# Attention values as four 64x64 TensorE tiles behind the scores' tiles, denominators summed by VectorE

## Chip, cores and metric

One Trainium2 chip, all 8 cores. Each core computes one sequence of the batch and takes no part in another's. The time is device microseconds of the slowest core. In each core TensorE multiplies matrices into eight PSUM banks, VectorE (DVE) and ScalarE (ACT) work on elements, GpSimd (POOL) and the SP queue mostly issue transfers.

## The reference

A decoder layer for `x` (8, 4096, 1024): a SwiGLU feed-forward (half step), then token mixing, then a second SwiGLU feed-forward and a last norm. Half the channels of the mixing are eight heads of causal attention with a decay, half are a short gated convolution:

```python
proj = h @ w_in                       # q, k, v, forget logits, conv channels
F = jnp.cumsum(log_f, axis=-1)
s = jnp.einsum('bhqd,bhkd->bhqk', qb, kb).astype(jnp.float32) * scale
s = s + F[:, :, q0:q1, None] - F[:, :, None, :q1]
s = jnp.where(kpos[None, :] <= qpos[:, None], s, -jnp.inf)
p = jax.nn.softmax(s, axis=-1)
out = jnp.einsum('bhqk,bhkd->bhqd', p.astype(v.dtype), vb)
...
y = rmsnorm(y.reshape(B, S, N_GROUPS, HEAD_DIM), g)   # per head
return y.reshape(B, S, MIX_WIDTH) @ w_out
```

The norm per head follows the softmax, so the kernel never divides by the denominator D: the norm of the undivided output with EPS times D squared in place of EPS gives the same.

## The kernel before

The sequence is cut into NB = 8 blocks of TB = 512 tokens, with channels on the partitions. First the first feed-forward runs for all blocks. Then, for i = 0 to 7, TensorE runs `in_proj(i)`, `attention(i)` and `out_proj(i)`; the second feed-forward of block i-1 (`ffn2`, a generator of 528 matmuls of 512 columns) is dealt out between the attention's matmuls of block i by `fill`: 468 over the steps and TAIL = 60 behind them. In block 7, REST = 70 of the 528 are left over and run behind `out_proj(7)`; the last feed-forward follows.

`attention(i)` has 4 (4i + 4) steps, one for each head pair `pr` and each key block `kb` of 128 keys. `qk(i, s)` (L433) multiplies keys by queries: two heads, each with 64 rows of the array, into two PSUM banks, side by side. In the four diagonal key blocks the columns shrink from 512 to 384, 256 and 128, and a mask is added by a matmul with the identity (L439). ScalarE takes the exponential of each of the two banks (`exps`, L779) into a bf16 tile `pt`. `pv(s)` (L557) multiplies values by `pt`, one matmul of 128 rows for each head: the stationary operand is 128 columns of `Vc` (64 value channels and ones columns, so that the denominator comes out as a row beside them). Scores use two buffers of two banks (`score_tile`) in block 0 and in blocks above EARLY = 4, otherwise one. Fillers use the banks 6 and 7, up to block 4 the four banks 2, 6, 3, 7.

Behind the last key block of a pair, VectorE scales the two output banks (`po_copy`, L1174), ScalarE squares them (L849, L850), TensorE sums the squares (`gn`, L567, L568; L571 for the convolution), ScalarE takes Ln and Exp (`gn_ln`, L763 to L769), VectorE scales into `yT` (`ga_scale` L1184, `gc_scale` L1057). Each of these is placed by hand at a step of the next pair. All engines run their own lists in order, and wait on semaphores.

## Time and profile before

| | |
|---|---|
| median of 3 runs | 3056.91 us (3054.62 to 3057.19) |
| profiled execution | 3056.82 us |
| its span (slowest core) | 3055.3 us |
| TensorE busy | 2889.6 us (95%) |
| ScalarE busy | 1487.1 us (49%) |
| VectorE busy | 1127.7 us (37%) |
| granted TensorE clock of the cores | 0.983 to 0.989 |

The profile shows one execution on the slowest core. A matmul's shown duration includes its way through the array, so the distance between starts, not the duration, is what a stream of them costs. In the order in time, rows of the same kind are merged with their count; weight loads (PEld) run beside matmuls (PE).

### The profile page before, as it was taken

The page shows a single profiled execution, that of the slowest core. Times are in us where ns is not written, and L with a number is a line of the kernel's source. Part 1 is how long each engine was busy: PE and PEld are TensorE (multiplying, and loading weights), DVE is VectorE, ACT ScalarE, POOL GpSimd, SP SyncE. Part 2 cuts the span into 40 slices and gives each one's busy share as a digit, 9 for nine tenths or more (in the row PEclk, how much of TensorE's full clock was granted, in tenths as well). Part 3 has the DMA queues.
Part 4 walks back from the last instruction along what each step waited for, and adds up shares of the span by engine and source line. Part 5 has one row for each costly group of instructions (what it writes and reads, how often), then busy time and mean ns, then how long its engine had stood idle before and what let it go on. Part 6 is the DMA issues. An engine that isn't in the chain of part 4 may idle for free.

```text
span 3055.3 us, 42942 instructions; the slowest of 8 cores (3040.8 to 3055.3 us)
## 1 busy us (share of the span) xinstructions
PE 2889.6 (95%) x13840; PEld 1247.5 (41%) x13840; DVE 1127.7 (37%) x1832; ACT 1487.1 (49%) x2483; POOL 180.2 (6%) x322
## 2 busy tenths in 40 slices
PE   3999899999999979999999999999999999999997
PEld 1444344444444434444343343344334333433343
DVE  4322443443443344344343243234224322521343
ACT  3202142423423454545546645665774777588631
POOL 1010211111110000000000000000000000000000
PEclk9999899999999979999999999999999999999998
DMA  9473968667666334354363354235226322621253
GB/s 267 79 137 98 214 142 210 146 155 202 139 157 162 113 116 150 111 173 146 100 189 120 95 154 148 85 100 191 76 76 188 102 78 73 190 64 61 84 179 117
DMA packets 109317, 411.44 MB, mean 135 GB/s; under 512 B 14192, under 2 KB 14192, under 8 KB 102384
## 3 DMA queue, kind: packets, MB, share of 16 engines
q1 hardware_dynamic: 85968, 294.37, 31.1%
q0 software_dynamic: 23136, 114.33, 17.0%
q8 instruction: 122, 2.00, 0.3%
q14 instruction: 91, 0.75, 0.1%
HBM read 404.99 MB, written 72.37 MB: 156 GB/s over the span
## 4 chain that ended last, share of the span: by engine, by line
PE 84%; ACT 5%; DMA 4%; issue 4%; DVE 3%; SPq 0%; POOL 0%; DVEq 0%; ACTq 0%; POOLq 0%
PE pb L511 19%; PE pb L359 16%; PE pb L523 10%; PE pb L379 8%; PE pb L557 8%; PE pb L433 5%; PE pb L494 5%; PE pb L604 4%; PE pb L466 3%; PE pb L454 2%; PE pb L347 2%; ACT pt L779 1%; DMA wsl<-sin 1%; DMA xb<-xc 1%; DMA ada_late<-ada 1%
## 5 line engine op out<-in xcount | busy, mean ns | idle before, releaser
L779 ACT ACTIVATE pt<-pb,biasT 128x512 bf16<-128x512 f32 (+3 forms) x1152 | 684.4, 649 | 343.9 <-PE pb L433 226.0
L511 PE MATMUL pb<-hF,wsl 128*128 128x512 bf16 x2816 | 725.4, 380 | 7.9 <-DVE sg L1148 4.9
L511 PEld LDWEIGHTS pb<-hF,wsl 128*128 128x128 bf16 x2816 | 258.8, 98 | 326.5 <-issue 62.8
L721 ACT ACTIVATE sl<-pb 128x512 bf16<-128x512 f32 x176 | 104.5, 594 | 542.0 <-PE pb L359 541.8
L557 PE MATMUL pb<-pt,Vc 128*128 128x512 bf16 (+3 forms) x1152 | 331.9, 366 | 26.6 <-DVE osb L1174 13.8
L359 PE MATMUL pb<-hT,W1g 128*128 128x512 bf16 x1408 | 339.4, 383 | 11.0 <-ACT hT L697 6.3
L523 PE MATMUL pb<-actT,wsl 128*128 128x512 bf16 x1408 | 343.7, 379 | 0.3 <-DVE actT L1156 0.3
L359 PE MATMUL pb<-hT,W1u 128*128 128x512 bf16 x1408 | 336.7, 382 | 0.0
L1148 DVE SCALAR_TENSOR_TENSOR sg<-th,pb 128x512 bf16<-128x512 f32 x176 | 121.0, 688 | 546.7 <-ACT th L838 497.4
L379 PE MATMUL pb<-actT,wd 128*128 128x512 bf16 x1192 | 264.5, 382 | 6.6 <-DVE actT L990 6.6
L433 PE MATMUL pb<-qT,KT 64*128 64x512 bf16 (+3 forms) x1152 | 215.5, 370 | 28.8 <-ACT nt L765 21.9
L990 DVE TENSOR_TENSOR actT<-pb,sl 128x512 bf16<-128x512 f32 x154 | 106.5, 692 | 357.8 <-PE pb L359 291.9
L670 ACT ACTIVATE sq<-xb 128x512 bf16<-128x512 f32 x256 | 145.7, 620 | 151.3 <-DMA xb<-xc 50.2
L359 PEld LDWEIGHTS pb<-hT,W1g 128*128 128x128 bf16 x1408 | 138.8, 99 | 180.7 <-issue 22.1
L359 PEld LDWEIGHTS pb<-hT,W1u 128*128 128x128 bf16 x1408 | 138.6, 98 | 168.3 <-issue 4.8
L523 PEld LDWEIGHTS pb<-actT,wsl 128*128 128x128 bf16 x1408 | 132.4, 98 | 156.3 <-issue 15.4
L1163 DVE SCALAR_TENSOR_TENSOR xb<-pb,gcol,xb 128x512 f32<-128x512 f32 x128 | 95.6, 750 | 258.8 <-PE pb L523 258.8
L379 PEld LDWEIGHTS pb<-actT,wd 128*128 128x128 bf16 x1192 | 117.2, 98 | 150.1 <-issue 12.7
L494 PE MATMUL pb<-hT,wsl 128*128 128x512 bf16 x768 | 172.3, 382 | 3.5 <-DMA wsl<-sin 3.4
L1156 DVE TENSOR_TENSOR actT<-pb,sg 128x512 bf16<-128x512 f32 x176 | 121.7, 691 | 142.8 <-PE pb L511 134.3
L433 PEld LDWEIGHTS pb<-qT,KT 64*128 64x128 bf16 x1152 | 56.4, 93 | 274.7 <-issue 274.5
L974 DVE SCALAR_TENSOR_TENSOR nt<-xb,acol,rs 128x512 f32<-128x512 f32 x192 | 135.8, 748 | 78.2 <-ACT rs L688 62.5
(135 smaller groups left out, 2296.5 us busy)
## 6 DMA issues: line engine op xcount, KB each, us to landing
wsl<-sin SPq DMA_DIRECT2D x88, 512.0 KB, 5.1
wsl<-s2g SPq DMA_DIRECT2D x88, 512.0 KB, 3.7
wsl<-s2u SPq DMA_DIRECT2D x88, 512.0 KB, 3.6
ada_late<-ada POOLq DMA_DIRECT2D x96, 256.0 KB, 7.8
wsl<-s2d SPq DMA_DIRECT2D x64, 384.0 KB, 3.1
wsl<-s2d SPq DMA_DIRECT2D x64, 320.0 KB, 2.9
wd<-s1d SPq DMA_DIRECT2D x48, 384.0 KB, 20.0
wsl<-sout SPq DMA_DIRECT2D x32, 512.0 KB, 4.3
```

What stands on the lines that cost most here:

```text
L359: mm = e.matmul(ps[:], W[:, fc, kc, :], hx[:, kc, :], start=(kc == 0), stop=(kc == 7))
L379: mm = e.matmul(ps[:], dv[:, j, :], act_tile(i, j), start=(j == 0), stop=(j == nf - 1))
L433: mm = e.matmul(both[half][:, n0:TB], KT[b0:b0 + 64, pr, kb * 128:(kb + 1) * 128], qT[b0:b0 + 64, pr, n0:TB], start=True, stop=(dq < 0))
L494: mm = e.matmul(ps[:], wv[:, kc, (cc % 2) * 128:(cc % 2 + 1) * 128], hT[:, kc, :], start=(kc == 0), stop=(kc == 7))
L511: mm = e.matmul(ps[:], wv[:, kc, (fc % 2) * 128:(fc % 2 + 1) * 128], hF[:, kc, :], start=(kc == 0), stop=(kc == 7))
L523: mm = e.matmul(ps[:], dv[:, j, :], actT[:, j, :], start=(j == 0), stop=(j == nf - 1))
L557: mm = e.matmul(po[:, n0:TB], Vc[:, kb, pr, c0:c0 + 128], pt[(2 * s + half) % 6][:, n0:TB], start=(kb == 0), stop=(kb == nkb - 1))
L604: mm = e.matmul(ps[:], wv[:, kc, (dc % 2) * 128:(dc % 2 + 1) * 128], yT[:, kc, :], start=(kc == 0), stop=(kc == 7))
L670: e.activation(sq[dc][:], xb[i % 2][:, dc, :], AF.Square).then_inc(a_sq, 1)
L779: e.activation(pt[(2 * s + half) % 6][:, n0:TB], ps[:, n0:TB], AF.Exp, bias=biasT[:, kb, h:h + 1], scale=0.125).then_inc(a_p, 1)
L974: e.scalar_tensor_tensor(nt[dc % 2][:], xb[i % 2][:, dc, :], acol[:, l * 8 + dc:l * 8 + dc + 1], r[:], ALU.mult, ALU.mult).then_inc(sem, 1)
L1156: e.tensor_tensor(actT[:, name[2] - f0, :], ps[:], sg2[n % 2][:], ALU.mult).then_inc(v_act2, 1)
```

## The change

Scores are computed as four tiles of 64 rows by 64 columns (head by half of the key block) in place of two of 64 by 128; masks likewise. Values are four tiles of 64x64 (half of the key block by head) in place of two full matmuls: each half of the keys has a PSUM bank of its own, with both heads in it, and VectorE adds the two banks when it copies. The values of step s now always follow the scores of step s+1 with no filler between. The denominators no longer come from ones columns: VectorE adds the `pt` tiles over the key blocks (`den_step`), and two matmuls per head pair (`den_sum`) sum over the partitions; VectorE scales and squares the result (`den_scale`), and the group norm takes it in by the matrix `we_b`. `pt` becomes 4 tiles for both heads in place of 6 for one; for i > 0 the first diagonal key block is done last. REST falls from 70 to 40. Four more constants are set.

```diff
@@ qk: scores and masks
-                for half in range(2):
-                    b0 = 64 * half
-                    mm = e.matmul(both[half][:, n0:TB], KT[b0:b0 + 64, pr, kb * 128:(kb + 1) * 128],
-                                  qT[b0:b0 + 64, pr, n0:TB], start=True, stop=(dq < 0))
+                for part in range(2):
+                    for half in range(2):
+                        b0, k0 = 64 * half, 64 * part
+                        mm = e.matmul(both[half][k0:k0 + 64, n0:TB],
+                                      KT[b0:b0 + 64, pr, kb * 128 + k0:kb * 128 + k0 + 64],
+                                      qT[b0:b0 + 64, pr, n0:TB], start=True, stop=(dq < 0))
...
+                            mm = e.matmul(both[half][k0:k0 + 64, n0:n0 + 128], ident_b[b0:b0 + 64, b0:b0 + 64],
+                                          mask_b[b0:b0 + 64, part, :], start=False, stop=True)
@@ pv: values
-                        mm = e.matmul(po[:, n0:TB], Vc[:, kb, pr, c0:c0 + 128], pt[(2 * s + half) % 6][:, n0:TB],
-                                      start=(kb == 0), stop=(kb == nkb - 1))
+                    pe.wait_ge(a_p, 2 * (step0(i) + s) + 2)
                     for half in range(2):
+                        for part in range(2):
+                            k0, c0, h0 = 64 * part, 66 * half, 64 * half
+                            mm = e.matmul(G.tile(("po", i, pr, part))[h0:h0 + 64, n0:TB],
+                                          Vc[k0:k0 + 64, kb, pr, c0:c0 + 64], pt[s % 4][k0:k0 + 64, half, n0:TB],
+                                          start=(j == 0), stop=(j == nkb - 1))
@@ denominators and group norm on TensorE
+                def den_sum(pr):
+                    pe.wait_ge(v_den, den_at[(i, (pr + 1) * nkb - 1)])
+                    bank = G.next(rings[-1]) if 0 < i <= EARLY else score_tile(i)
+                    ps = open_group(("D", i, pr), v_ds, 2 * (4 * i + pr) + 1, bank)
+                    e.matmul(ps[:], wa_b[:], dacc[:, 0, :], start=True, stop=False)
+                    mm = e.matmul(ps[:], wb_b[:], dacc[:, 1, :], start=False, stop=True)
...
-                    e.matmul(ps[:], wa_b[0:65, :], osq[0][0:65, :], start=True, stop=False)
-                    mm = e.matmul(ps[:], wb_b[:], osq[1][:], start=False, stop=True)
+                    e.matmul(ps[:], blk_b[:], osq[:], start=True, stop=False)
+                    mm = e.matmul(ps[:], we_b[:], dsc[:], start=False, stop=True)
@@ order of a step on TensorE
-                    if 0 < s < len(steps) - 1 and i > EARLY:
-                        qk(i, s + 1)
-                    fill(total * (2 * s + 1) // (2 * len(steps)), (i, s, 0))
-                    if 0 < s < len(steps) - 1 and i <= EARLY:
+                    if 0 < s < len(steps) - 1:
                         qk(i, s + 1)
                     pv(s)
-                    fill(total * (2 * s + 2) // (2 * len(steps)), (i, s, 1))
+                    fill(total * (s + 1) // len(steps), (i, s))
+                    if s >= nkb and s % nkb == 0:
+                        den_sum(s // nkb - 1)
                     if s >= nkb and s % nkb == 2:
                         gn(s // nkb - 1)
@@ exps on ScalarE waits for the reader of its tile
+                if s >= 4 or i > 0:
+                    act.wait_ge(v_den, pt_read(i, s - 4) if s >= 4 else pt_read(i - 1, 4 * nkb_of(i - 1) + s - 4))
@@ VectorE: output copy, denominators
+                for part, ps, dst in ((0, ps0, osb), (1, ps1, otmp)):
+                    e.tensor_tensor(dst[:].rearrange("p (a t) -> p a t", a=4), ps[:].rearrange("p (a t) -> p a t", a=4),
+                                    fsc[:, :, pr][:, :, None].broadcast_to([128, 4, 128]), ALU.mult).then_inc(v_po, 1)
+                dve.wait_ge(v_po, n + 2)
+                e.tensor_tensor(osb[:], osb[:], otmp[:], ALU.add).then_inc(v_po, 1)
...
+                if kb < 4 * i:
+                    part = psum2[j % 4 // 2]
+                    e.tensor_tensor(part[:], pt[(s - 1) % 4][:], new[:], ALU.add).then_inc(v_den, 1)
+                    if j % 4 == 3:
+                        dve.wait_ge(v_den, n + 1)
+                        if j == 3:
+                            e.tensor_tensor(den[:], psum2[0][:], psum2[1][:], ALU.add).then_inc(v_den, 1)
+                        else:
+                            e.tensor_tensor(psum2[0][:], psum2[0][:], psum2[1][:], ALU.add).then_inc(v_den, 1)
+                            dve.wait_ge(v_den, n + 2)
+                            e.tensor_tensor(den[:], den[:], psum2[0][:], ALU.add).then_inc(v_den, 1)
+                    return
+                if j == 0:
+                    e.tensor_copy(den[:], new[:]).then_inc(v_den, 1)
+                    return
+                if j < nkb - 1 or i == 0:
+                    e.tensor_tensor(den[:, :, n0:TB], den[:, :, n0:TB], new[:, :, n0:TB], ALU.add).then_inc(v_den, 1)
...
+                        e.tensor_tensor(dacc[:], den[:], new[:], ALU.add).then_inc(v_den, 1)
```

On VectorE, `den_step` stands first in each step, then the scalings and the output copy where the step has them, then the fillers' copies, then `den_scale`. Of the sums `psum2` is written in bf16 and `den` in f32.

## Rows read from the trace of the kernel before

**Rows 1.** The page: engines' busy time, share of the span, instructions.

```profile
PE 2889.6 (95%) x13840; PEld 1247.5 (41%) x13840; DVE 1127.7 (37%) x1832; ACT 1487.1 (49%) x2483; POOL 180.2 (6%) x322
```

**Rows 2.** Windows, attention of blocks 0 to 7: span; PE, PEld, DVE, ACT, POOL, clock.

```profile
1095.20:1131.70 36.50, 21.05 (x101) 7.71 (x100) 14.06 (x21) 24.28 (x51) 4.65 (x5) 0.67 0.16 58
1191.90:1338.20 146.30, 141.85 (x697) 60.86 (x695) 55.76 (x82) 68.42 (x116) 4.70 (x5) 1.00 0.41 129
1398.60:1560.30 161.70, 155.43 (x762) 64.47 (x760) 55.10 (x80) 88.81 (x148) 4.64 (x5) 1.00 0.37 115
1620.60:1799.30 178.70, 169.48 (x826) 67.48 (x823) 55.98 (x82) 108.57 (x180) 4.63 (x5) 1.00 0.34 107
1859.90:2051.90 192.00, 183.54 (x890) 71.30 (x889) 55.32 (x80) 128.04 (x212) 4.64 (x5) 1.00 0.31 98
2111.90:2318.30 206.40, 198.53 (x953) 73.95 (x952) 56.47 (x82) 147.32 (x244) 4.64 (x5) 1.00 0.30 92
2378.50:2601.30 222.80, 213.69 (x1018) 77.71 (x1018) 55.42 (x80) 167.28 (x276) 4.65 (x5) 0.99 0.27 84
2662.10:2888.40 226.30, 213.57 (x1012) 74.26 (x1012) 50.11 (x73) 187.26 (x308) 4.11 (x4) 0.99 0.22 68
```

**Rows 3.** Order in time, a step of block 7: start us, us, what.

```profile
2800.98 0.39 PE L433 MATMUL pb<-qT,KT 64*128 64x512 bf16 x2
...
2801.30 0.39 PE L523 MATMUL pb<-actT,wsl 128*128 128x512 bf16 x1
2801.46 1.26 ACT L779 ACTIVATE pt<-pb,biasT 128x512 bf16<-128x512 f32 x2 [0.24 <-PE pb L433]
2801.53 0.59 PE L557 MATMUL pb<-pt,Vc 128*128 128x512 bf16 x2
2801.96 0.59 PE L523 MATMUL pb<-actT,wsl 128*128 128x512 bf16 x2
2802.49 0.39 PE L433 MATMUL pb<-qT,KT 64*128 64x512 bf16 x2
```

**Rows 4.** Order in time, a diagonal step of block 2 with its masks.

```profile
1459.89 0.34 PE L433 MATMUL pb<-qT,KT 64*128 64x384 bf16 x2
...
1460.15 0.28 PE L439 MATMUL pb<-mask_b,ident_b 128*128 128x128 bf16 x2
...
1460.28 0.59 PE L557 MATMUL pb<-pt,Vc 128*128 128x512 bf16 x2
```

**Rows 5.** Order in time, block 7: weight loads of a score pair; a release.

```profile
2771.04 0.10 PEld L433 LDWEIGHTS pb<-qT,KT 64*128 64x128 bf16 x2 [0.42 <-issue]
...
2772.76 0.59 ACT L765 ACTIVATE nt<-pb 128x512 f32<-128x512 f32 x1
...
2773.50 0.39 PE L433 MATMUL pb<-qT,KT 64*128 64x512 bf16 x2 [0.88 <-ACT nt L765]
```

**Rows 6.** Groups by form, VectorE and ScalarE: busy us, mean ns; idle before.

```profile
L1057 DVE SCALAR_TENSOR_TENSOR yT<-gsrc,vecs_s,nt 128x512 bf16<-128x512 f32 x32 | 24.0, 751 | 1.0
...
L1139 DVE TENSOR_TENSOR gsrc<-gsrc,y 128x512 f32<-128x512 f32 x32 | 22.2, 693 | 5.5 <-DVE y L1134 5.5
...
L1174 DVE TENSOR_TENSOR osb<-pb,fsc 128x512 f32<-128x512 f32 x32 | 21.7, 677 | 0.0
...
L1108 DVE SCALAR_TENSOR_TENSOR biasT<-mid,Gall 128x256 f32<-128x256 f32 x1 | 0.4, 424 | 0.2 <-DVE fval L1104 0.2
...
L838 ACT ACTIVATE th<-pb 128x512 f32<-128x512 f32 x176 | 104.9, 596 | 88.6 <-PE pb L511 87.8
```

**Rows 7.** Order in time, start of the span.

```profile
6.99 0.15 POOL L1407 MEMSET wb_b<- 64x64 bf16 x1
...
10.09 0.49 DVE L927 TENSOR_SCALAR mod_acc<-ada_early,scol 128x512 f32<-128x512 f32 x1 [10.09 <-DMA ada_early<-adae]
```

**Rows 8.** Order in time, behind the last output projection.

```profile
2914.45 0.72 ACT L714 ACTIVATE hF<-nt,modc 128x512 bf16<-128x512 f32 x1 [0.22 <-DVE nt L974]
...
2918.93 6.42 PE L511 MATMUL pb<-hF,wsl 128*128 128x512 bf16 x29
```

More of the change, by code:

```diff
@@ L175, in build_program @@
                   [act1a[:, j, :] for j in range(10)] + [act1b[:, j, :] for j in range(2)]]
-        rs = [at(f"rs{k}", room(2048), [128, TB], F32) for k in range(2)]
+        o_rs = [room(2048) for k in range(2)]
+        rs = [at(f"rs{k}", o_rs[k], [128, TB], F32) for k in range(2)]
+        gnr = rs[0]
+        otmp = at("otmp", o_osb + 2048, [128, TB], F32)
+        psum2 = [at(f"psum2{k}", (o_osb + 2048, o_rs[1])[k], [128, 2, TB], BF16) for k in range(2)]
         ones_f = at("ones_f", room(512), [128, 128], F32)
@@ L252, in nkb_of, with key_blocks, den_ops, pt_read @@
             return 4 * i + 4
+        def key_blocks(i):
+            own = [4 * i, 4 * i + 1, 4 * i + 2, 4 * i + 3]
+            return own if i == 0 else list(range(4 * i)) + own[1:] + own[:1]
         def pair_steps(i):
-            return [(pr, kb) for pr in range(4) for kb in range(nkb_of(i))]
+            return [(pr, kb) for pr in range(4) for kb in key_blocks(i)]
         def step0(i):
             return sum(4 * nkb_of(j) for j in range(i))
+        def den_ops(i, j):
+            if i == 0:
+                return 2 if j == 3 else 1
+            if j >= 4 * i or j % 4 == 1:
+                return 1
+            return 0 if j % 2 == 0 else 2 if j == 3 else 3
+        den_at = {}
+        n_den = 0
+        for bi in range(NB):
+            for bs in range(4 * nkb_of(bi)):
+                n_den += den_ops(bi, bs % nkb_of(bi))
+                den_at[(bi, bs)] = n_den
+        def pt_read(i, s):
+            j = s % nkb_of(i)
+            return den_at[(i, s + 1)] if i > 0 and j < 4 * i and j % 2 == 0 else den_at[(i, s)]
         def norms_in_order():
@@ new lines, in pv @@
+                    pe.wait_ge(a_v, 4 * i + 4)
+                    pe.wait_ge(v_v, 4 * i + 4)
+                    pe.wait_ge(a_p, 2 * (step0(i) + s) + 2)
+                    for half in range(2):
+                        for part in range(2):
+                            k0, c0, h0 = 64 * part, 66 * half, 64 * half
+                            mm = e.matmul(G.tile(("po", i, pr, part))[h0:h0 + 64, n0:TB],
+                                          Vc[k0:k0 + 64, kb, pr, c0:c0 + 64], pt[s % 4][k0:k0 + 64, half, n0:TB],
+                                          start=(j == 0), stop=(j == nkb - 1))
+                            if j == nkb - 1 and half == 1:
+                                close_group(mm, ("po", i, pr, part))
@@ L1167, in po_copy @@
                 if pr > 0:
[L1168 to L1177 removed]
+                    dve.wait_ge(a_gsq, 4 * i + pr)
@@ L1179, in ga_scale @@
             def ga_scale(i, pr):
                 dve.wait_ge(a_grs, 4 * i + pr + 1)
[L1181 to L1186 removed]
+                dve.wait_ge(v_po, 12 * i + 3 * pr + 3)
```

187 lines of the change are left out of this document (113 added, 74 removed).

## Prediction

> **What bounds the kernel now.** The first view is the page's busy line: TensorE is busy for 95% of the span, no other engine for half of it [rows 1]. A change to TensorE's work therefore counts, unless the stage it lies in has another limit, so I cut the attention stage of each of the eight query blocks out by windows [rows 2]. Blocks 1 to 7 have TensorE busy for 94 to 97% of their time at full clock. Block 0 has no feed-forward work to fill in and is a chain with 14 us of VectorE in 36.5 us. ScalarE, which does the exponentials, grows from 68 of 146 us (block 1) to 187 of 226 us (block 7); in the late blocks it stands close behind.
>
> The third view is the order in time of one step (one head pair, one key block) in block 7 [rows 3]. A score pair starts at 2800.98 and the next instruction 0.32 us later; two value matmuls take 0.43 us, so one pass of 512 columns is 0.215 us. The pair itself is one pass side by side, so 0.10 us behind it is lost, and about 0.11 us is lost ahead of the next pair too (two filling matmuls from 2801.96 should end their issue at 2802.39, the pair starts at 2802.49). A step is 1.51 us: 0.215 scores, 0.21 loss around them, 0.43 values, three filling passes 0.65. ScalarE has 0.24 us free in it. That the sum closes shows that the step is bound by TensorE, not by a wait.
>
> **The change, part by part.** There are 16 i full steps in block i (448 in all) and 16 diagonal steps in each of 8 blocks, in which the columns shrink to 512, 384, 256 and 128, on average 0.625 of a pass.
>
> (a) Values as four 64x64 tiles. Four together should take one pass in place of two: 0.215 us a full step, 448 of them, 96.3 us. On the diagonal 0.135 us a step. The loss at the change of shape stays: filler, scores, values, filler has one entry and one exit, as before.
>
> (b) Masks. Two matmuls of 128 columns one behind the other took 0.13 us [rows 4]; four side by side take half, 0.06 less. With (a) 0.19 us for 112 diagonal steps of blocks 1 to 7: 21 us.
>
> (c) Denominators on TensorE. Two passes per head pair, 0.43 us, 28 pairs in blocks 1 to 7: plus 12 us. The group-norm matmuls keep their number.
>
> (d) Does the score quad cost more than the pair? The trace has no column tiles. The pair's two weight loads fill 0.10 us together where one has 0.09, at the same time as its matmuls [rows 5]; so nothing is the lower bound. The upper bound is that all extra loads stand one behind the other, which is the first rival. I take 0.03 us a step, near the pair, over some 400 steps that are not limited otherwise: plus 12 us. The value quad's loads have the score quad's pass to hide under. The rule that speaks against this stands in the Trainium skill, "TensorEngine Tiling (Array Packing)", Tile-to-Partition Mapping: column tiling switches the fast weight load off, and "TensorE: Matmul & The Clock Gate", LDWEIGHTS, gives the columns divided by 1.2 GHz, an estimate of 53 ns for 64 columns. Three such loads in a row would add 0.16 us a step, some 70 us over the steps of rival 1; the first page also says that tiles load and multiply independently, and by that nothing is added. No row here decides.
>
> (e) The place of the values. Before, filling matmuls stood between scores and values in the late blocks (blocks above 4); now values(s) follow scores(s+1) at once, so less time passes between scores(s) and values(s). Chain: scores start to first exponential 0.48 us, two exponentials 1.26 us [rows 3], from the end of a ScalarE instruction to the waiting TensorE instruction 0.15 us (2773.35 to 2773.50) [rows 5], value quad 0.215, loss 0.21, filler, and then scores(s+2). These are two steps, so a step is at least (2.31 + filler)/2, where TensorE's own work is 0.64 + filler. Filler is 428/128 passes in block 7 (0.72 us; the number left over falls from 70 to 40), 468/112 in block 6 (0.90), 468/96 in block 5 (1.05). Block 7: 1.51 by the chain against 1.36 by work, thus no gain on today's 1.51. Block 6: 1.60 against today's 1.75, a gain of 0.15 for 96 steps. Block 5: 1.68 either way, full gain. In blocks 1 to 4 there is one score buffer only, so a step is at least 0.48 + 1.26 + 0.15 = 1.89 us; block 4 has 0.64 + 468/80 passes = 1.90 us of work: full gain, but no slack. So (a) loses 0.215 x 112 = 24 us in block 7 and 0.06 x 96 = 6 us in block 6: plus 30 us.
>
> (f) Tightness. The tanh of the feed-forward (22 a block, 0.60 us each [rows 6]) and the four group-norm rounds fall into a ScalarE queue that has less room. The new denominator group also takes a score buffer in blocks 5 to 7 until VectorE has read it, so that the scores behind it wait for the exponentials just running: I take 0.5 us for each of 12. With some 3 us each for blocks 4 to 7: plus 18 us.
>
> (g) VectorE. Each four full key blocks add three bf16 adds of 1024 elements and one f32 add; the first four of a pair, one less. An f32 add of 512 elements took 0.69 us, and 1.05 ns lie in each further element (0.42 at 256) [rows 6]: 1.23 us at 1024. The bf16 adds are bounded by 0.69 us (two elements a cycle) and 1.23 us (one). In block 7: 24 x (3 x 0.69 + 1.23) + 4 x 2.61 = 90 us, diagonal adds 4 x 3.3 = 13 us, the third step of the output copy, the scaling and squaring of the denominators, less one of the two attention output scalings (the convolution one stays): 5 us. 50 busy becomes 158 of some 220 us at the low bound, 201 at the high one. Neither is above the stage's time, and I take the low bound, and no cost. The exponentials now also wait for VectorE to have read their buffer four steps back; who waits behind them are tanh and the next exponentials, and that has three steps of slack. "VectorE: DVE Perf Modes", the perf-mode tier table (Trainium skill), puts a bf16 add in SBUF at twice the f32 rate, by which the low bound would hold.
>
> (h) Block 0. Nothing hides VectorE. Per pair: a copy of 1024 (about 1.0, from 0.49 for 512 [rows 7]), adds 0.96 + 0.69 + 0.42, the copy to bf16 about 1.0, three output operations 2.05, two for the denominators 1.35, two scalings 1.5 [rows 6]: 9.0 us, 36 us for four, plus the waits between engines and a longer end. 36.5 becomes 46 (38 to 54): plus 10 us.
>
> (i) The end. Fewer passes are left over behind the last output projection: 30 fewer, 6.5 us, which block 7 has inside instead (its steps stay at 1.51 us by the chain of (e) although they hold more filler). The last normalized tile ended at 2915.2 and its reader came at 2918.9, 3.7 us of slack [rows 8]; 6.5 us are taken: minus 6.5, plus 2 of waiting: minus 4.5 us. The four further constants on GpSimd cost nothing: the last ends at 7.1 us, VectorE first works at 10.1, when its data lands [rows 7], and they are 0.2 us each. The two exponentials for the block factors in place of one are 0.2 us for each block, under TensorE's projections.
>
> Sum: -96.3 - 21 + 12 + 12 + 30 + 18 + 10 - 4.5 = **-40 us**. The profiled execution took 3056.8 us (span 3055.3), the median of three is 3056.9, so both stand for the same: **3017 us**.
>
> **The rivals.**
> 1. Slower: the four weight loads of a score quad stand in a row behind the drain. Price: three more of 0.092 us [rows 5], 0.28 us a step, on 320 steps of blocks 1 to 5, and half of it (it is one of two steps' terms) on 240 steps: 88 + 33 = 121 us, in place of the 12 of (d): 3126 us. It decides from (40 + 12)/440 = 0.12 us a step, 1.3 loads. For it: entry into the narrow shape already costs 0.1 us and no row has column tiles. Against it: the pair's loads stand side by side.
> 2. VectorE holds: bf16 adds at 1.23 us. It is then busy for 90% of block 7, and buffers come back late. Each round of adds and output copies then delays scores and exponentials: I price it at 8 us in blocks 7 and 6 each, 4 in block 5: 3037 us.
> 3. The chain of (e) doesn't hold, as the exponentials run ahead, and the quads are free: the 30 of (e) less 12 that ScalarE's 83% load keeps, and the 12 of (d) go: 2987 us.
>
> **How the numbers follow.** Forecast 0.57, own range 3000 to 3030; rival 1 0.14; rival 2 0.12; rival 3 0.17. Within 0.2% (6 us) is about what a measurement can tell from no change: only a partial rival 1 (one to one and a half loads) ends there, 0.04; slower 0.13, faster 0.83. The range goes from 2979 (rival 3 with block 0 at its low bound) to 3060, which leaves out most of rival 1.
>
> **What would show it.** The order in time of block 7 should have scores and values as eight tiles in about 0.43 us plus one entry and one exit, steps of 1.5 us, and values waiting for the exponentials; in block 5 a step of 1.7 us with no such wait. Blocks 1 to 4 should shorten by 5, 8, 12 and 12 us, block 5 by 14, block 6 by 12, block 7 stay (it has 6.5 us more filler), block 0 grow by 10. VectorE's bf16 adds show 0.69 or 1.23 us. A gap between the tiles of a quad would show rival 1. I am wrong in sign if that gap is over 0.12 us a step.

## The result: slower by 0.7%, and the profile after

The changed kernel took 3080.9 us (median of 4 runs) against 3056.2 us for the kernel before on the same chip. The ratio is 1.0066, with a 95% interval of 1.0047 to 1.0086: a small loss, but clear of the noise. Some executions of any kernel run slow, with one half of the chip's cores at a lower clock; apart from the medians just given, times and ratios leave them out, and e12's trace, which is of one, is read on the other half only. The forecast was 3017 us with a range of 2979 to 3060. It has the wrong sign, and the range doesn't hold the time.

The profiled execution took 3081.96 us, with a span of 3080.4 us on its slowest core, core 5. Its page gives the busy line:

```profile
PE 2846.6 (92%) x16464; PEld 1202.7 (39%) x16464; DVE 1588.7 (52%) x2448; ACT 1478.7 (48%) x2459; POOL 188.9 (6%) x325
```

Against [rows 1], TensorE is busy for 43 us less, yet the span is 25 us longer: 68 us of new idle time. VectorE is busy for 461 us more, with the adds and copies that it was given. The windows of the eight attention blocks have the columns of [rows 2], on the same core (behind the clock stand the share and the rate of transfers):

```profile
1104.10:1147.20 43.10, 21.10 (x197) 6.90 (x197) 34.29 (x50) 22.42 (x47) 5.67 (x5) 0.57 0.14 48
1207.70:1356.90 149.20, 140.87 (x861) 58.09 (x861) 81.54 (x119) 67.03 (x112) 5.45 (x5) 0.98 0.42 127
1417.20:1576.70 159.50, 151.82 (x990) 59.30 (x990) 92.95 (x133) 86.84 (x144) 5.26 (x5) 0.98 0.38 117
1636.80:1811.30 174.50, 164.09 (x1117) 60.44 (x1117) 106.92 (x151) 106.86 (x176) 4.95 (x5) 0.97 0.36 108
1871.60:2059.50 187.90, 172.78 (x1246) 61.45 (x1246) 118.59 (x165) 127.01 (x208) 6.84 (x5) 0.99 0.33 99
2119.70:2327.20 207.50, 189.20 (x1372) 68.26 (x1373) 134.13 (x183) 146.34 (x240) 4.96 (x5) 0.98 0.31 92
2387.50:2612.50 225.00, 205.20 (x1502) 71.15 (x1502) 145.49 (x197) 166.42 (x272) 5.28 (x5) 0.97 0.28 83
2672.60:2918.80 246.20, 214.83 (x1589) 70.33 (x1589) 155.22 (x211) 185.20 (x304) 6.37 (x4) 0.97 0.23 68
```

Blocks 1 to 7 had a granted clock of 0.99 to 1.00 before; now it is 0.97 to 0.99. Length by length against [rows 2], with the best version of the experiments (e12, shown below) beside it:

| | forecast | changed, core 5 | changed, core 7 | e12, core 5 |
|---|---|---|---|---|
| before attention 0 | 0 | +8.9 | +7.1 | see e4 |
| block 0 | +10 | +6.6 | +7.2 | +6.5 |
| blocks 1, 2, 3, 4 | -5, -8, -12, -12 | +2.9, -2.2, -4.2, -4.1 | +2.9, -2.4, -4.2, -3.8 | -0.8, -9.9, -11.9, -7.6 |
| blocks 5, 6 | -14, -12 | +1.1, +2.2 | -1.9, -0.3 | -1.3, -1.1 |
| block 7 | 0 | +19.9 | +17.7 | +11.1 |
| behind attention 7 | -4.5 | -5.3 | -5.0 | -5.3 |

The row "before attention 0" gives the start of the first attention (1104.1 us after 1095.2 on core 5). On core 5 the items add up to 8.9 + 22.2 - 5.3 = 25.8 us, and the span grew by 25.1; the stretches between the blocks are 1 us shorter.

**The plain step is as forecast.** Order in time, block 7 of the changed kernel (core 5), as in [rows 3]:

```profile
2799.76 0.41 PE L465 MATMUL pb<-qT,KT 64*64 64x512 bf16 x4
2800.00 0.39 PE L594 MATMUL pb<-pt,Vc 64*64 64x512 bf16 x4
...
2800.32 0.82 PE L560 MATMUL pb<-actT,wsl 128*128 128x512 bf16 x3
...
2804.30 0.41 PE L465 MATMUL pb<-qT,KT 64*64 64x512 bf16 x4
...
2804.82 1.27 ACT L830 ACTIVATE pt<-pb,biasT 128x512 bf16<-128x512 f32 x2 [0.26 <-PE pb L465]
...
2806.23 0.41 PE L594 MATMUL pb<-pt,Vc 64*64 64x512 bf16 x4
...
2806.58 0.82 PE L560 MATMUL pb<-actT,wsl 128*128 128x512 bf16 x3
2807.33 0.41 PE L465 MATMUL pb<-qT,KT 64*64 64x512 bf16 x4
```

Four score tiles start, and the first value tile comes 0.24 us later; one pass is 0.215 us. The value quad has its follower after 0.32 us, a pass and the known 0.1 us of a change of shape. From the first of eight tiles to the next filler it is 0.56 us. The forecast's chain is there too: scores 2804.30, exponentials 2804.82, values 2806.23, filler 2806.58, scores 2807.33. These are two steps in 3.03 us, 1.52 us each. The entry hasn't grown either: from the filler at 2806.58 to the scores at 2807.33 it is 0.75 us, three passes and 0.10 us.

**What is not as forecast** is what TensorE now waits for: around the group-norm rounds and the changes of head pair, and in blocks 5 to 7 for the exponentials. First the changed kernel's waits of TensorE over the span (core 5): what waited for whom, us in total, times, longest.

```profile
PE pb L594 <- ACT pt L830: 46.7, 57, 3.7
PE pb L465 <- ACT nt L814: 36.5, 21, 2.4
...
PE pb L594 <- DVE otmp L1228: 23.6, 12, 7.3
```

Of the kernel before, the same view of that core has 12.4, 21.9 and 13.8 us (the last for the output copy under its old name). The first row, values that wait for the exponentials, grew most, and nearly all of it lies in blocks 5, 6 and 7. The same view over each of these blocks, before and then changed:

```profile
PE pb L557 <- ACT pt L779: 3.4, 8, 0.7
...
PE pb L557 <- ACT pt L779: 2.7, 9, 0.7
...
PE pb L557 <- ACT pt L779: 5.7, 13, 0.9
```

```profile
PE pb L594 <- ACT pt L830: 9.0, 9, 1.8
...
PE pb L594 <- ACT pt L830: 16.0, 16, 3.7
...
PE pb L594 <- ACT pt L830: 19.7, 28, 3.7
```

That is 33 us more. Then the order in time of a group-norm round of block 1:

```profile
1246.16 3.20 PE L548 MATMUL pb<-hF,wsl 128*128 128x512 bf16 x14
...
1249.19 0.38 PE L614 MATMUL pb<-osq,blk_b 128*128 128x512 bf16 x1
...
1249.87 1.28 ACT L812 ACT_TABLE_LOAD   x1 [2.48 <-PE pb L615]
...
1251.65 0.59 ACT L814 ACTIVATE nt<-pb 128x512 f32<-128x512 f32 x1
...
1252.39 0.36 PE L465 MATMUL pb<-qT,KT 64*64 64x384 bf16 x4 [2.39 <-ACT nt L814]
...
1252.95 5.10 PE L548 MATMUL pb<-hF,wsl 128*128 128x512 bf16 x15
```

All filler of the step stands ahead of the round. The scores behind it need the PSUM buffer that the round's last logarithm (L814) reads, and there is nothing to do for 2.39 us. Three of these make 7.2 us a block. The filler behind then takes 5.10 us for 15 matmuls, 0.34 us each, where 14 took 3.20 us just before, 0.23 each. So behind 2.4 us of idling part of it ran at the clock's lower level. The window of that stretch (columns as above) has a granted clock of 0.70:

```profile
1252.40:1258.10 5.70, 5.70 (x31) 2.22 (x35) 2.60 (x4) 4.31 (x7) 0.00 (x0) 0.70 0.00 0
```

In the kernel before, half of the step's filler stood between the round and the next scores, and 0.66 us of waiting was left. Order in time, block 1 of the kernel before, core 5:

```profile
1235.52 1.89 PE L511 MATMUL pb<-hF,wsl 128*128 128x512 bf16 x8
1238.07 0.39 PE L433 MATMUL pb<-qT,KT 64*128 64x512 bf16 x2 [0.66 <-ACT nt L765]
```

### The profile page after: what moved, and what is told of

It is laid out like the page before. It is cut to its first block, busy times and chain, and to the rows that moved or that the text cites. A ratio compares the mean times of both kernels' runs of the same rounds, so it can differ in the third digit from the quotient of the medians.

```text
span 3080.4 us, 49925 instructions; the slowest of 8 cores (3062.1 to 3080.4 us)
## 1 busy us (share of the span) xinstructions
PE 2846.6 (92%) x16464; PEld 1202.7 (39%) x16464; DVE 1588.7 (52%) x2448; ACT 1478.7 (48%) x2459; POOL 188.9 (6%) x325
## 4 chain that ended last, share of the span: by engine, by line
PE 80%; ACT 6%; issue 5%; DVE 4%; DMA 4%; DVEq 0%; POOL 0%; ACTq 0%; SPq 0%; POOLq 0%
PE pb L548 19%; PE pb L390 16%; PE pb L560 10%; PE pb L410 9%; PE pb L531 5%; PE pb L465 5%; PE pb L594 4%; PE pb L653 4%; PE pb L503 4%; ACT pt L830 2%; PE pb L491 2%; PE pb L378 2%; DMA ada_late<-ada 1%; DMA xb<-xc 1%; DVE mod_acc L983 1%
## 5 line engine op out<-in xcount | busy, mean ns | idle before, releaser
L548 PE MATMUL pb<-hF,wsl 128*128 128x512 bf16 x2816 | 698.3, 386 | 5.9 <-ACT gsrc L883 1.8
L548 PEld LDWEIGHTS pb<-hF,wsl 128*128 128x128 bf16 x2816 | 243.1, 99 | 376.1 <-issue 147.9
L594 PE MATMUL pb<-pt,Vc 64*64 64x512 bf16 (+3 forms) x2304 | 224.8, 376 | 72.2 <-ACT pt L830 46.7
L465 PE MATMUL pb<-qT,KT 64*64 64x512 bf16 (+3 forms) x2304 | 230.3, 389 | 43.9 <-ACT nt L814 36.5
L719 ACT ACTIVATE sq<-xb 128x512 bf16<-128x512 f32 x256 | 146.2, 622 | 156.9 <-DMA xb<-xc 49.1
L1258 DVE TENSOR_TENSOR psum<-pt,pt 128x1024 bf16<-128x1024 bf16 x224 | 153.9, 687 | 57.5 <-ACT pt L830 55.5
L465 PEld LDWEIGHTS pb<-qT,KT 64*64 64x64 bf16 x2304 | 66.9, 104 | 294.7 <-issue 294.7
```

What stands on the lines that cost most here:

```text
L465: mm = e.matmul(both[half][k0:k0 + 64, n0:TB], KT[b0:b0 + 64, pr, kb * 128 + k0:kb * 128 + k0 + 64], qT[b0:b0 + 64, pr, n0:TB], start=True ...
L548: mm = e.matmul(ps[:], wv[:, kc, (fc % 2) * 128:(fc % 2 + 1) * 128], hF[:, kc, :], start=(kc == 0), stop=(kc == 7))
L594: mm = e.matmul(G.tile(("po", i, pr, part))[h0:h0 + 64, n0:TB], Vc[k0:k0 + 64, kb, pr, c0:c0 + 64], pt[s % 4][k0:k0 + 64, half, n0:TB], st ...
L719: e.activation(sq[dc][:], xb[i % 2][:, dc, :], AF.Square).then_inc(a_sq, 1)
L1258: e.tensor_tensor(part[:], pt[(s - 1) % 4][:], new[:], ALU.add).then_inc(v_den, 1)
```

## The experiments

Each ratio is to runs of the kernel before on the same chip. The start of the first attention stood between 1078 and 1108 us over the traces and cores read here, so the readings rest on the block lengths. These differ from core to core too: in the changed kernel's trace blocks 1 to 4 together are 667.8 to 670.9 us, blocks 5 and 6 428.2 to 433.0, block 7 245.9 to 246.4. Differences under 3 to 5 us in the first two columns of lengths therefore show nothing. All lengths are of core 7, in us:

| | ratio to before (95%) | blocks 1 to 4 | 5 and 6 | 7 |
|---|---|---|---|---|
| before | 1 | 678.3 | 430.5 | 228.4 |
| changed | 1.0066 (1.0047 to 1.0086) | 670.8 | 428.3 | 246.1 |
| e1 half the filler ahead of the scores, 1 to 4 | 1.002 (0.9997 to 1.0042) | 656.1 | 433.5 | 246.3 |
| e2 scores two ahead, 5 to 7 | 1.0115 (1.0049 to 1.018) | 671.0 | 449.6 | 246.8 |
| e3 most adds left out | 1.003 (1.0007 to 1.0053) | 666.8 | 426.5 | 240.1 |
| e4 constants late | 1.0045 (1.0016 to 1.0074) | 667.7 | 430.6 | 246.0 |
| e5 ten filler behind each round | 1.0004 (0.9968 to 1.0041) | 653.9 | 439.5 | 239.7 |
| e6 kernel before, new order alone | 1.0073 (1.0041 to 1.0104) | 696.6 | 437.6 | 227.9 |
| e7 kernel before, 4 memsets more | 1.0009 (0.9982 to 1.0035) | 678.3 | 429.1 | 226.8 |
| e8 filler between scores and values, 5 to 7 | 1.0109 (1.0006 to 1.0211) | 670.2 | 448.5 | 245.5 |
| e9 output copy ahead of the last add | one run, 3074.5 us | 668.2 | 427.5 | 240.8 |
| e10 cures together | 0.9969 (0.9948 to 0.999) | 650.9 | 431.0 | 240.9 |
| e11 cures and copy ahead | two runs, 3046.8 and 3048.7 us | 649.5 | 427.3 | 238.6 |
| e12 the same, copy ahead in 4 to 7 | 0.9933 (0.991 to 0.9956) | 650.6 | 428.3 | 238.8 |

A second reading cuts the distances from one start of the scores to the next (L465; L433 before) in two: the seven steps that begin with each of a block's three changes of pair, which hold the copy, the denominators and the group-norm round, and all others but the block's first two. Core 7, us:

| | block 4 around, others | block 5 | block 6 | block 7 |
|---|---|---|---|---|
| before | 53.9, 119.6 | 49.5, 136.8 | 50.4, 155.0 | 50.1, 160.1 |
| changed | 58.5, 110.4 | 54.7, 128.4 | 55.9, 148.1 | 58.0, 165.8 |
| e3 (most adds left out) | 57.3, 110.8 | 54.6, 126.9 | 56.8, 147.3 | 54.6, 164.1 |
| e6 (order alone) | 59.1, 119.8 | 53.4, 137.8 | 52.6, 155.9 | 49.1, 161.1 |
| e9 (copy ahead) | 56.9, 110.4 | 54.2, 128.4 | 54.8, 148.1 | 52.8, 165.7 |
| e12 | 54.8, 110.6 | 54.5, 128.7 | 54.7, 148.4 | 52.5, 164.9 |

The median plain step goes from 2.15 to 1.96 us in block 4, from 1.94 to 1.74 in block 5, from 1.72 to 1.64 in block 6, and from 1.51 to 1.53 in block 7. But in some of these steps the values wait for the exponentials, so the mean gain is smaller: over the "others" of the table 0.16, 0.12 and 0.08 us a step in blocks 4, 5 and 6, and a loss of 0.05 in block 7. More is given back around the changes of pair.

### e1: half of the filler ahead of the scores in blocks 1 to 4

```diff
+                    if 0 < i <= EARLY:
+                        fill(total * (2 * s + 1) // (2 * len(steps)), (i, s))
                     if 0 < s < len(steps) - 1:
                         qk(i, s + 1)
                     pv(s)
```

> The changed kernel, with half of a step's filling matmuls put back ahead of the scores in blocks 1 to 4, so that again filler stands between a group-norm round and the scores that need its buffer. Theory A (the order of a step uncovers the group norm in the blocks with one score buffer): the wait of the scores for ScalarE's norm (7.2 us in block 1) falls to about 2 us, the clock losses behind it go, each of blocks 1 to 4 is 5 to 8 us shorter, the time falls from 3081 to about 3054 us. Rival B (VectorE's added work holds these blocks): under 5 us. Rival C (the four tiles themselves or the power they draw lower the clock): the granted clock stays at 0.97 to 0.98 and the gain is under 8 us.

Blocks 1 to 4 shortened by 14.7 us (3.0, 5.6, 3.1 and 3.2, where 5 to 8 each had been expected), in block 1 the longest wait for the logarithm is 0.66 us again, and its clock is 1.00. Order in time of such a round, core 5:

```profile
1232.74 1.89 PE L548 MATMUL pb<-hF,wsl 128*128 128x512 bf16 x8
1235.29 0.36 PE L465 MATMUL pb<-qT,KT 64*64 64x384 bf16 x4 [0.66 <-ACT nt L816]
```

About half of the early blocks' loss lies in the place of the filler, and the clock that came back to 1.00 with the four tiles in place speaks against rival C. The time is not shorter than before, as blocks 5 to 7 are untouched.

### e2 and e8: other orders for blocks 5 to 7

e2 puts the scores two steps ahead; e8 puts half of the filler between scores and values, as the kernel before had it.

```diff
# e2
-                    if 0 < s < len(steps) - 1:
-                        qk(i, s + 1)
+                    if i > EARLY and s < len(steps) - 2:
+                        qk(i, s + 2)
+                    if i <= EARLY and 0 < s < len(steps) - 1:
+                        qk(i, s + 1)
# e8
                         qk(i, s + 1)
+                    if i > EARLY:
+                        fill(total * (2 * s + 1) // (2 * len(steps)), (i, s))
                     pv(s)
```

> The changed kernel, with the scores issued two steps ahead of the values in blocks 5 to 7 (both buffers in use). Theory A (the chain scores, exponential, values, filler bounds a late step at 1.5 us): a plain step of block 7 falls from 1.52 to 1.3 to 1.4 us, block 7 is 15 to 20 us shorter, blocks 5 and 6 some 3 to 6, the time falls to about 3056 us. Rival B (ScalarE or VectorE is full in block 7): block 7 shortens by under 5 us.

> The changed kernel, with half of the filler between scores and values again in blocks 5 to 7, as in the kernel before. The values then come 0.3 to 0.4 us later behind their scores, but TensorE changes its tile shape four times a step instead of twice, 0.2 us a step. Theory A (chain scores, exponential, values bounds the late step): block 7 stays within 5 us of 246, block 6 is 5 to 15 us longer, block 5 some 15 us longer, as there the 0.2 us is added to a step bound by TensorE. Rival B (the missing filler between scores and values is what costs in the late blocks): blocks 6 and 7 some 10 us shorter.

Both lengthen blocks 5 and 6 by some 20 us; e8's ratio alone, from two runs, has too wide an interval to tell. With the scores two ahead the plain steps lose the chain (block 6 1.53 us, block 7 1.48, not the 1.3 to 1.4 expected), and block 7 is no shorter, where 15 to 20 us had been expected. The seven steps around a change of pair grow from 54.7 to 67.8 us in block 5: scores issued earlier also meet a buffer that isn't free yet, as TensorE's waits show. TensorE's waits in block 5, e2, core 7:

```profile
PE pb L465 <- ACT pt L832: 22.0, 15, 4.6
```

With filler between (e8), the plain step of block 5 is 1.97 us in place of 1.74: a second entry and exit of the narrow shape, 0.23 us, more than all that the value quad gained. So neither order is better for these blocks as a whole.

### e3: most of VectorE's adds left out

Full key blocks behind a pair's first are not added, so the denominators lack them.

```diff
-            if j >= 4 * i or j % 4 == 1:
-                return 1
-            return 0 if j % 2 == 0 else 2 if j == 3 else 3
+            return 1 if j >= 4 * i or j == 0 else 0
```

> The changed kernel without VectorE's additions over the full key blocks (one copy for each head pair stays, and the additions of the diagonal blocks), so the denominators leave out most keys; TensorE and ScalarE do the same as in the changed kernel. Theory A (VectorE is seldom what comes last): 5 to 15 us less, nearly all in blocks 5 to 7 by the wait for the output copy. Rival B (VectorE's 400 us of added work is what ate the gain): 40 to 60 us less.

On core 7 blocks 5 and 6 are 1.8 us shorter, block 7 6.0, blocks 1 to 4 4.0. But as means over the eight cores blocks 1 to 4 are the same (670.5 after 670.1), blocks 5 and 6 2.7 us shorter and block 7 5.7. So VectorE's adds cost about 8 us in all, most of it in block 7, not the main part of the loss. The values' waits for the exponentials hardly change without them: 9.0, 13.3 and 19.0 us in blocks 5 to 7 on core 5, after 9.0, 16.0 and 19.7. VectorE's groups by form have the forecast's low price for the bf16 add, 687 ns for 1024 elements:

```profile
L1258 DVE TENSOR_TENSOR psum<-pt,pt 128x1024 bf16<-128x1024 bf16 x224 | 153.9, 687 | 57.5 <-ACT pt L830 55.5 <-DVE den L1266 0.7 <-issue 0.2
...
L1266 DVE TENSOR_TENSOR den<-den,psum 128x1024 f32<-128x1024 f32 x84 | 102.9, 1225 | 9.1 <-DVE psum L1264 0.5
...
L1262 DVE TENSOR_TENSOR den<-psum,psum 128x1024 f32<-128x1024 bf16 x28 | 39.4, 1408 | 2.9
```

(These rows are of the changed kernel.)

### e4 and e7: GpSimd's constants and the first weight loads

The first feed-forward matmul that waits for loads stands at 57.29 us before and 62.64 after, since the load issues on GpSimd's queue begin 5.4 us later. Order in time, the changed kernel, core 5:

```profile
35.70 5.90 DVE L983 SCALAR_TENSOR_TENSOR mod_acc<-ada_early,scol,mod_acc 128x512 f32<-128x512 f32 x7
...
44.62 0.69 POOL L1490 DMA_DIRECT2D W1g<-w1g  x1 [35.78 <-DVE mod_acc L980]
...
62.64 3.37 PE L390 MATMUL pb<-hT,W1g 128*128 128x512 bf16 x8 [10.38 <-DMA W1u<-w1u]
```

Before, the last constant is that of [rows 7] at 6.99 us, now it stands at 8.69; the first issue stood at 39.23 us. On all eight cores the issue is at 38.3 to 39.3 us before and 43.6 to 45.2 after. e4 sets all constants but two behind these issues, and moves TensorE's and VectorE's waits for the whole list behind the first feed-forward (VectorE's first operation starts at 9.9 us either way); e7 adds four memsets to the kernel before.

```diff
# e4: the block of the issues, from cast_d1 to cast_d1(1), moves up as it is
-            pe.wait_ge(p_const, N_CONST)
+            pe.wait_ge(p_const, 2)
...
+            pe.wait_ge(p_const, N_CONST)
             for i in range(NB):
...
-            dve.wait_ge(p_const, N_CONST)
...
             const(e.memset(mean_b[:], 1.0 / 1024.0))
+
+            def cast_d1(h):
...
+            cast_d1(1)
             const(e.memset(tri_f[:], 1.0))
...
# e7: in the kernel before
+            for k in range(4):
+                const(e.memset(hist[:], 0.0))
```

> The changed kernel, in which GpSimd sets only the two constants that are needed at the start (ones and the mean), and the other 21 behind the issues of the first feed-forward's weight loads. Theory A (the longer list of GpSimd instructions ahead of its first weight load delays that load from 39 to 44.6 us, and later transfers with it): the first weight load goes back to 39 us or earlier and the scores of block 0 start 5 to 10 us earlier, 3071 to 3076 us. Rival B (the later start of block 0 has to do with transfers or the clock and not with GpSimd's list): first load earlier, but block 0 at the same time; or no change in either.

> The kernel before, with four more memsets (of a tile that is zero already) in GpSimd's list ahead of the first weight load, as the changed kernel has. Theory A (the longer list delays the first weight load): that load is issued at 43 to 46 us in place of 38 to 39 us, and the first matmul of the feed-forward comes 5 us later; the time grows by 3 to 8 us. Rival B (something else of the changed kernel delays it): the load stays at 39 us and the time is the same.

With the constants late the first issue is at 38.0 to 39.9 us on all cores. Order in time of e4, core 5:

```profile
39.76 0.68 POOL L1491 DMA_DIRECT2D W1g<-w1g  x1 [38.17 <-DVE mod_acc L984]
...
58.07 2.72 PE L390 MATMUL pb<-hT,W1g 128*128 128x512 bf16 x6 [4.47 <-DMA W1u<-w1u]
```

With four small memsets more in the kernel before it stays at 38.1 to 39.6, so the number of constants alone is not the cause. That the new list, placed ahead of the issues, costs them 5 us is shown; how it does is open. The traces narrow it down. The first issue waits for VectorE's 20th accumulation into `mod_acc`, the third of the seven in the row at 35.70, which ends at 38.2 us in the changed kernel and at 38.6 in the kernel before, long behind the last constant in both. Behind its end the issue follows after 0.65 us on every core of the seven traces without the new list ahead, and after 6.0 to 7.3 us on every core of the seven traces with it. In these, and only in these, transfers of the queue for instructions fall into the gap, two of 8 KB on every core (at 42.3 and 42.8 us on core 5 of the changed kernel). That GpSimd waits there for its own next instructions fits all fourteen traces, but no run varies it, so it is argued only.

The 5 us at the first loads carry on to the first attention: the median of its start over the eight cores is 1092.4 to 1097.6 us in the seven traces with the new list ahead, 1089.1 to 1090.1 in e4, e10 and e11, and 1086.3 to 1088.8 in the kernel before, e6 and e7. The rest of the 9 us on core 5 is within what executions differ by. e4's ratio of 1.0045 is lower than 1.0066 by about the 5 us, though the intervals overlap.

### e5: ten filler matmuls behind each group-norm round

```diff
-                    fill(total * (s + 1) // len(steps), (i, s))
+                    share = (total - 3 * 10) * (s + 1) // len(steps) if i > 0 else 0
+                    fill(share + 10 * rounds if i > 0 else 0, (i, s))
...
                     if s >= nkb and s % nkb == 2:
                         gn(s // nkb - 1)
+                        rounds += 1
+                        fill(share + 10 * rounds if i > 0 else 0, (i, s))
```

> The changed kernel, with 10 filling matmuls of each block held back for each of the three group-norm rounds inside it and issued right behind that round's matmuls; the order scores, values, filler is kept everywhere. Theory A (the group-norm rounds, with nothing behind them, leave TensorE idle, and its clock falls after the longer waits): the wait of the scores for ScalarE's norm (7.2 us in block 1, each of three 2.4 us) goes to under 1 us, the clock of blocks 1 to 4 returns to 1.00, blocks 1 to 4 are 5 to 8 us shorter each, blocks 5 to 7 some 5 to 10 us each; 45 us in all. Rival B (the waits move to the filler's own buffers, as tanh stands behind the norm on ScalarE): waits of L548 for sg and tanh of the same size come up, gain under 10 us.

Order in time of a round of block 1, core 7:

```profile
1239.63 2.32 PE L548 MATMUL pb<-hF,wsl 128*128 128x512 bf16 x10
1242.18 0.36 PE L465 MATMUL pb<-qT,KT 64*64 64x384 bf16 x4 [0.23 <-ACT nt L818]
```

The wait shrinks from 2.39 to 0.23 us. Blocks 1 to 3 gain 5.2, 7.3 and 6.0 us and block 7 6.4 us, block 4 stays (189.6 us after 188.0 on core 7, but 186.6 on core 5 after 187.7), and block 5 loses 6.0 and block 6 5.2. There the ten matmuls run into a product that depends on tanh, which sits in ScalarE's queue behind the round. Order in time of block 5:

```profile
2151.37 0.69 DVE L1205 SCALAR_TENSOR_TENSOR sg<-th,pb 128x512 bf16<-128x512 f32 x1 [7.46 <-ACT th L897]
2152.20 2.29 PE L548 MATMUL pb<-hF,wsl 128*128 128x512 bf16 x5 [5.04 <-DVE sg L1205]
```

Cover helps only if it doesn't itself depend on the engine that it is to bridge.

### e6: the kernel before with the new order of a step alone

```diff
-                    if 0 < s < len(steps) - 1 and i > EARLY:
-                        qk(i, s + 1)
-                    fill(total * (2 * s + 1) // (2 * len(steps)), (i, s, 0))
-                    if 0 < s < len(steps) - 1 and i <= EARLY:
+                    if 0 < s < len(steps) - 1:
                         qk(i, s + 1)
                     pv(s)
```

> The kernel before, with the changed kernel's order of a step alone: scores, values, then all filler, in all blocks. Theory A (the order, not the tiles, costs what the tiles save): blocks 1 to 4 longer by 3 to 6 us each as in the changed kernel against e1, blocks 5 to 7 longer by 5 to 20 us each, as values then follow the scores at once; 30 to 50 us longer in all. Rival B (the order is harmless without the denominator work): under 8 us.

Two matmuls for the values, ones columns, no adds on VectorE, and yet 18.3 us more in blocks 1 to 4 (13 to 20 over the cores). Blocks 5 to 7, for which 5 to 20 us each had been expected, are 7.1 us longer together in 5 and 6 and no longer in 7. TensorE's waits in block 1 of e6 and of the changed kernel are the same 7.2 us:

```profile
PE pb L433 <- ACT nt L762: 7.2, 3, 2.4
```

By the second reading the order alone adds 5.2 us around the changes of pair in block 4 (of the 4.6 that the change adds), 3.9 of 5.2 in block 5, 2.2 of 5.5 in block 6, and -1.0 of 7.9 in block 7. So the order explains what goes wrong in the early blocks and most of it in block 5, and nothing of block 7. (Around the changes of pair single cores differ by up to 3 us.)

### e9: the output copy ahead of the last denominator add

```diff
-                    den_step(i, s)
+                    if i == 0 or s % nkb < nkb - 1:
+                        den_step(i, s)
...
                     if s % nkb == nkb - 1:
                         po_copy(i, s // nkb)
+                        if i > 0:
+                            den_step(i, s)
...
-                    if s >= nkb and s % nkb == 0:
+                    if s >= nkb and s % nkb == (1 if i > 0 else 0):
                         den_scale(i, s // nkb - 1)
```

The two denominator matmuls on TensorE move by the same step.

> Changed kernel with one thing moved: at the end of a head pair VectorE copies the values out of PSUM before the last denominator add, not behind it, and the two denominator matmuls come one step later. In the changed kernel the scores-to-scores distance at each change of pair in block 5 is 3.4, 3.2 and 3.9 us against 1.75 us before (core 7), where the next pair's value quad waits for the copy. Theory A (VectorE's order causes it): the last add, 1.2 us, leaves the path, each change of pair shortens by about 1.2 us, so blocks 5, 6 and 7 by 3 to 4.5 us each (core 7: 204.5, 223.8, 246.1 become about 201, 220, 242), blocks 1 to 4 by 0 to 2. Theory B (the three copies alone, 0.7 + 0.7 + 1.2 us, set it, or the exponentials do): blocks 5 to 7 within 1 us of the changed kernel.

Order in time at the first change of pair of block 5, the changed kernel, core 7:

```profile
2147.32 0.41 PE L594 MATMUL pb<-pt,Vc 64*64 64x512 bf16 x4
...
2147.83 1.22 DVE L1284 TENSOR_TENSOR dacc<-den,pt 128x1024 bf16<-128x1024 f32 x1
...
2148.97 0.69 DVE L1228 TENSOR_TENSOR osb<-pb,fsc 128x512 f32<-128x512 f32 x1
...
2150.50 0.41 PE L594 MATMUL pb<-pt,Vc 64*64 64x512 bf16 x4 [1.24 <-DVE otmp L1228]
```

and the same place in e9:

```profile
2145.39 0.41 PE L594 MATMUL pb<-pt,Vc 64*64 64x512 bf16 x4
...
2146.05 0.69 DVE L1228 TENSOR_TENSOR osb<-pb,fsc 128x512 f32<-128x512 f32 x1
...
2147.59 0.41 PE L594 MATMUL pb<-pt,Vc 64*64 64x512 bf16 x4 [0.26 <-DVE otmp L1228]
```

The last values of a pair to the first of the next take 3.18 us in the one and 2.20 in the other. The mechanism of theory A is right at this place, but its sum is not: block 7 is 5.3 us shorter, blocks 5 and 6 only 0.2 and 0.6. Around the changes of pair 0.5 us is left of the gain in block 5, 1.1 in block 6 and 5.2 in block 7. In block 5 a later step takes it back: the fifth of the seven at the second change of pair grows from 3.72 to 4.84 us. What decides there was not tried.

### e10, e11, e12: the cures together

e10 has the late constants, ten filler behind each round in blocks 1, 2, 3 and 7, and half the filler ahead of the scores in block 4. e11 adds e9's order in blocks 1 to 7, e12 in blocks 4 to 7.

> Changed kernel with the three cures that gained alone: GpSimd's constants behind the first weight loads; ten filler matmuls held back and issued behind each group-norm round in blocks 1, 2, 3 and 7; half the filler ahead of the scores in block 4. If the gains add up (core 7): blocks 1 to 4 at 144, 152, 168.5, 185, block 5 and 6 as changed (204.5, 224), block 7 240, so 32 us less in the blocks, and about 8 us less before attention 0: near 3041 us, ratio to the kernel before 0.993 to 0.997. If they do not add (the clock falls or weights arrive late instead): blocks shorter but the time within 0.3% of the kernel before.

> The same, and the values copied out ahead of the last denominator add. By theory A of the run with that alone, 8 to 12 us less than the combination without it: about 3030 us, ratio 0.990 to 0.993. By theory B the same time as without it.

> The last combination, with VectorE's copy ahead of the last denominator add in blocks 4 to 7 alone (in the run with it everywhere block 1 took 146.5 us, without it 144.1). If that difference is the copy's doing, block 1 goes back to 144 to 145 and the rest stays: spans about 2 us shorter, profiled cores 3022 to 3043, ratio to the kernel before 0.994 to 0.997. If it is an effect of the granted clock, block 1 is still free to be 144 to 147 and the ratio the same as of the last. In both cases blocks 2 and 3 stay near 152 and 168, against 161.5 and 178.7 before.

The gains add up in the blocks: 20 us in blocks 1 to 4 and 7 in block 7. Window of e12's block 3 on core 5 (columns as above), with its clock back at 1.00:

```profile
1598.30:1765.10 166.80, 159.29 (x1117) 59.68 (x1116) 106.42 (x151) 106.60 (x176) 4.95 (x5) 1.00 0.38 114
```

e10's ratio is at the upper end of what was expected. e11's two runs, at 3047 us, miss the 3030 expected, though its blocks are 7 us shorter than e10's. e12 took 3037.8, 3039.7 and 3047.8 us, against 3059.6 to 3070.2 for the kernel before beside it: ratio 0.9933 (0.991 to 0.9956). So e10 and e12 beat both kernels, e12 by more. Block 1 took 144.3 to 145.5 us on the cores read, against 146.5 to 147.8 in e11, so the copy ahead costs about 2 us there.

## Why the prediction was wrong, step by step

**What bounds the kernel:** right as far as it went. TensorE at 94 to 97% in a block says what its work is worth only while its waits stay covered. The step of block 7 was read as bound by TensorE because the sum closed; with a pass less of work the changed kernel stays at 1.53 us, so ScalarE's chain stood right behind it, as part (e) says.

**(a), (b), (d) quads and masks:** the size is right. The median plain step fell by 0.19 us in block 4 and 0.20 in block 5, where (a) less (d) gives 0.185. With the rounds covered again (e12), block 2 is 9.7 us shorter on the cores read, against 8 forecast, and block 3 by 8.6 to 11.9, against 12; blocks 1 and 4 are 0.8 to 2.0 and 7.3 us shorter, against 5 and 12, so there not all is back. Rival 1 is refuted: the entry from filler into the scores is 0.10 us as before, and 0.24 us from the score quad to the value quad leaves 0.025 us over a pass, where the rival had 0.28. Of the two statements of the Trainium skill's "TensorEngine Tiling (Array Packing)" that the forecast weighed, the trace agrees with the second (tiles load and multiply independently); the 0.16 us a step by the first doesn't show.

**(c)** two more matmuls a pair: there, 0.21 us each.

**(e) the chain:** right in form for the plain step (3.03 us for two steps in the rows above, forecast 3.03), but steps with a longer wait are more frequent than forecast: block 5, called a full gain "with no such wait", has 9.0 us of them (3.4 before), and outside the changes of pair its mean gain is 0.12 us a step and block 6's 0.08 (forecast 0.15). And the step took its place only from the plain step: "now values(s) follow scores(s+1) at once" was priced for the exponentials and not for what else the filler in between had covered. In blocks 1 to 4 the move was called a full gain. This is **the step that failed** first. The trace of before had a row of the kind: the wait of 0.88 us for L765 in [rows 5]. In blocks 1 to 4 that wait came to 2.0, 3.9, 4.5 and 5.1 us (core 5); moving the filler ahead of the round made it 7.2 in each, 13 us more, and part of the work behind ran at the lower clock. e6 measures the order without the quads: 18.3 us in blocks 1 to 4. e1 and e5 take 14.7 and 16.9 us out of these blocks of the changed kernel.

**(f) tightness, 18 us, was mis-sized and misplaced.** This is the second half of the failure. Against the figures block by block, which leave (f) out, blocks 5 to 7 came out 49 us longer on core 5 and 42 on core 7. (f) priced the tanh, the rounds and the denominators' score buffer, and left out the change of head pair. There the copy of the values stands behind a 1.2 us add on VectorE, and the values wait longer for the exponentials. Measured around the changes of pair, the change costs 4.6, 5.2, 5.5 and 7.9 us in blocks 4 to 7, 23 us together, of which the two denominator matmuls of (c) are 1.3 a block. In block 7 the order of copy and last add is 5.2 of 7.9 (e9); without the adds of the full key blocks 3.4 are gone (e3, 54.6 us around); the two overlap. The plain steps of block 7 add 5.7 us, of which the 30 more filler matmuls, which the forecast had for nothing, are about 2: e10 takes 30 out of these steps, and they get 2.3 us shorter. For the rest, and for the longer waits for exponentials in blocks 5 and 6, no run names the cause; e3 says only that VectorE's adds are a small part of it. And the sum's -4.5 us for the end took the gain behind block 7 (measured -5.3), but not this price inside it. With the end the forecast's figures block by block add up to -57.5, not -40.

**(g) VectorE:** 687 ns for the bf16 add, as taken, so rival 2 in its form is out. "No cost" was wrong by about 8 us (e3). The load isn't too much on average, it stands in the way at certain places.

**(h) block 0:** +6.6 against +10, right in kind. **(i)** the end -5.3 against -4.5; but "the four further constants on GpSimd cost nothing" is wrong: they were judged by their own length, and the loads behind them came 5.4 us later.

**The rivals** all varied one part's price, and the one sign of a wrong sign that was named, a gap of over 0.12 us in a quad, stayed out: it is 0.025. None had the lost cover, whose weight turned out about that of the gain: 29 us less in blocks 1 to 4 than forecast, of which the cures return 20 to 23.

## What to carry to other kernels

When an order is changed to save an entry or exit, list every wait that the displaced work was covering, also the rare ones (here three a block), and look for each in the new order; idle time can also cost clock in the work behind it (0.70 here). A copy that frees a PSUM buffer goes ahead of adds that nobody waits for yet. And cover must not depend on the engine whose pause it bridges, as the ten matmuls of e5 did in block 5.

## What the runs showed of the hardware

- Four 64x64 tiles of 512 columns started 0.24 us ahead of the next four, against 0.215 us for one full pass: side by side, with no visible price for their weight loads. The entry from full matmuls stayed at 0.10 us.
- VectorE added 1024 elements in 687 ns with bf16 in and out, in 1225 ns with one f32 and one bf16 tile in and f32 out, and in 1408 ns from two bf16 tiles to f32, the longest of the three.
- After 2.39 us of idling a group of 15 matmuls took 5.10 us at a granted clock of 0.70 over the stretch; 14 just before it took 3.20 us.
- The first weight load on GpSimd's queue was issued 0.65 us behind the VectorE step that it waits for in seven traces, and 6.0 to 7.3 us behind it in the seven with the new list of constants ahead, though the list itself is only 1.7 us longer. In the latter alone, transfers of the queue for instructions fall into the gap.
